# The softmax's division moved from ScalarE to VectorE, the key casts from VectorE to ScalarE

## Time and profile before

| | us |
|---|---|
| time, median of 3 runs (lowest to highest) | 1684.24 (1683.13 to 1685.01) |
| the profiled execution, its own time | 1683.45 |
| span of the profile | 1681.6 |
| PE busy | 1621.8 (96% of the span) |
| DVE busy | 1087.3 (65%) |
| ACT busy | 694.0 (41%) |
| POOL busy | 665.3 (40%) |
| chain that ended last: PE, DVE, ACT | 83%, 6%, 3% |

### The profile page before, as it was taken

The page is one execution under the profiler, slowest core; times in us unless marked ns, Lnnn a source line. Parts: engine busy times, 40 slices in busy tenths (PEclk is TensorE's granted clock), DMA queues, the critical chain, the costliest instruction groups (busy, mean ns, idle before and its releaser), DMA issues.

```text
span 1681.6 us, 21300 instructions
## 1 busy us (share of the span) xinstructions
PE 1621.8 (96%) x8016; PEld 1358.2 (81%) x8016; DVE 1087.3 (65%) x1680; ACT 694.0 (41%) x1083; POOL 665.3 (40%) x470
## 2 busy tenths in 40 slices
PE   4999999999999999999999999999999999999997
PEld 3888888888888878878887878888888888888886
DVE  7649887734777620026606589987656679857977
ACT  2233544235888750021133453354455443433342
POOL 3132222151324243344445188666655513332334
PEclk9999999999999999999999999999999999999998
DMA  8121100111011121111234434555443498868672
GB/s 278 66 60 33 31 26 22 30 51 38 1 51 51 38 64 51 50 50 39 75 116 134 171 118 153 182 198 178 162 142 138 155 344 273 264 187 236 198 221 101
DMA packets 207925, 200.79 MB, mean 119 GB/s; under 512 B 8520, under 2 KB 178760, under 8 KB 205776
## 3 DMA queue, kind: packets, MB, share of 16 engines
q1 hardware_dynamic: 204656, 188.35, 36.0%
q10 hardware_dynamic: 3168, 11.08, 1.7%
HBM read 153.23 MB, written 46.17 MB: 119 GB/s over the span
## 4 chain that ended last, share of the span: by engine, by line
PE 83%; DVE 6%; ACT 3%; POOL 2%; issue 2%; DMA 2%; SPq 1%; ACTq 0%; DVEq 0%; POOLq 0%
PE dense L879 12%; PE dense L869 6%; PE dense L871 6%; PE dense L873 6%; PE dense L1169 3%; PE dense L1171 3%; PE dense L1170 3%; PE dense L1249 3%; PE dense L1251 3%; PE dense L1250 3%; PE mixA L991 2%; PE mixA L1169 2%; PE mixA L1171 2%; PE mixB L1171 2%; PE mixB L1169 2%
## 5 line engine op out<-in xcount | busy, mean ns | idle before, releaser
L879 PE MATMUL dense<-parts 128*128 128x512 f32 x1008 | 246.7, 396 | 1.3 <-ACT page L1327 1.3
L759 POOL CAST parts<-page 128x1024 fp32r<-128x1024 f32 x55 | 60.5, 1100 | 436.2 <-PE dense L873 214.8
L879 PEld LDWEIGHTS dense<-parts 128*128 128x128 f32 x1008 | 184.3, 188 | 36.8 <-POOL parts L762 1.5
L762 POOL TENSOR_TENSOR parts<-page,parts 128x512 fp32r<-128x512 f32 x134 | 192.0, 1453 | 45.1 <-ACT parts L1563 40.7
L869 PE MATMUL dense<-parts 128*128 128x512 f32 x544 | 191.0, 413 | 6.4 <-DVE page L1880 4.8
L871 PE MATMUL dense<-parts 128*128 128x512 f32 x544 | 179.7, 393 | 0.0
L873 PE MATMUL dense<-parts 128*128 128x512 f32 x544 | 179.0, 391 | 0.0
L843 POOL TENSOR_TENSOR parts<-page,parts 128x512 fp32r<-128x512 f32 x52 | 87.0, 1696 | 208.7 <-ACT parts L1683 208.7
L805 POOL TENSOR_TENSOR page<-page 128x512 f32<-128x512 f32 x80 | 122.4, 1530 | 65.7 <-PE dense L1171 25.8
L813 POOL TENSOR_TENSOR parts<-page,parts 128x512 fp32r<-128x512 f32 x80 | 115.7, 1448 | 50.6 <-ACT parts L1610 44.4
L873 PEld LDWEIGHTS dense<-parts 128*128 128x128 f32 x544 | 102.4, 188 | 22.8
(11 more groups left out here) (248 smaller groups left out, 3902.0 us busy)
## 6 DMA issues: line engine op xcount, KB each, us to landing
page<-in_w_ff SPq DMA_DIRECT2D x104, 512.0 KB, 5.9
page<-act_scratch SPq DMA_DIRECT2D x56, 512.0 KB, 5.8
page<-in_w_in SPq DMA_DIRECT2D x90, 256.0 KB, 3.3
act_scratch<-page SPq DMA_DIRECT2D x16, 1024.0 KB, 3.9
act_scratch<-page SPq DMA_DIRECT2D x16, 768.0 KB, 7.2
page<-in_w_o SPq DMA_DIRECT2D x32, 256.0 KB, 3.2
h_scratch<-page ACTq DMA_DIRECT2D x8, 512.0 KB, 2.7
page<-c_scratch SPq DMA_DIRECT2D x8, 512.0 KB, 5.1
```

The source lines that it names most:

```text
L762: ins = nc.gpsimd.tensor_tensor(R(lo, at, HALF), F(raw_page(c), at, HALF), R(hi, at, HALF).bitcast(F32), ALU.subtract)
L879: ins = mm(o, wlo if n == 2 else whi, x_, start=first and n == 0, stop=last and n == 2)
```

```diff
-        k_hi = sem("k_hi")
-        heads_high = lambda hh: NHG + (3 * hh + 3 if hh < 2 else hh + 5)
+        heads_high = lambda hh: NHG + 3 * hh + 3
...
     # PE scores and POOL split_head: the waits for k_hi go
-                if hh >= 2:
-                    pe.wait_ge(k_hi, 2 * hh - 2)
...
     # ACT, step G
-                if 1 <= G < 65:
-                    g = G - 1
-                    x_ = F(score_page(g), 0, (g % 8 + 1) * P)
-                    act.wait_ge(rinv_ready, g + 1)
-                    A(x_, x_, ACT.Identity, scale=rinv[:, g % 2, :]).then_inc(p_scaled, 1)
...
-                if G >= 8 and G % 8 == 1 and G // 8 + 1 < NFX:
-                    head_high(G // 8 + 1, 0)
+                if G >= 8 and 1 <= G % 8 <= 3 and G // 8 + 1 < NFX:
+                    head_high(G // 8 + 1, G % 8 - 1)
...
     # DVE, step G
                     dve.wait_ge(p_ready, g + 1)
-                    if g >= 2:
-                        dve.wait_ge(p_scaled, NHG + g - 1)
                     V.reciprocal(rinv[:, g % 2, :], psm[:, g % 4, :]).then_inc(rinv_ready, 1)
+                    dve.wait_ge(rinv_ready, g + 1)
+                    x_ = F(score_page(g), 0, (g % 8 + 1) * P)
+                    V.tensor_scalar(x_, x_, rinv[:, g % 2, :], None, ALU.mult).then_inc(p_scaled, 1)
...
-                if G >= 8 and G % 8 in (1, 2) and G // 8 + 1 < NFX:
-                    hh = G // 8 + 1
-                    own, other = qk_rows(hh % 2)
-                    dve.wait_ge(fk_ready, hh // 2 + 1)
-                    V.tensor_copy(R(PG_KS[hh % 2])[own if G % 8 == 1 else other, :], F(PG_FK)[own, :]).then_inc(k_hi, 1)
```

More of the change, by code:

```diff
@@ L725, in split_head @@
                 pool.wait_ge(qk_hi, heads_high(hh))
-                if hh >= 2:
-                    pool.wait_ge(k_hi, 2 * hh - 2)
                 if hh == 0:
```

## The result

| | before | after |
|---|---|---|
| time, median of 3 runs (lowest to highest), us | 1684.24 (1683.13 to 1685.01) | 1693.35 (1692.81 to 1694.22) |
| the profiled execution / its span, us | 1683.45 / 1681.6 | 1692.81 / 1690.9 |
| PE, DVE, ACT, POOL busy, us | 1621.8, 1087.3, 694.0, 665.3 | 1624.7, 1116.1, 660.7, 670.7 |

The kernel became slower: ratio 1.0056, 95% interval 1.0039 to 1.0073, 9.1 us by the medians. ACT lost 33 us of work, DVE gained 29, and neither number is the 9 us.

The account below looks back on a forecast made before the run. The prediction took PE to be the bound in the softmax steps; 5 us for the multiplication and 3 us for the key casts, less about 1 us at the stage's end, made +7 us: 1690.5 us, range 1684.5 to 1699.

Parts of the forecast that it names:

- PE is the bound; work that leaves ACT gains almost nothing by itself.: Softmax steps: PE busy 25.47 of 26 us per head, so only a longer chain from exponential to next eviction counts.
- The rival that the time would fall: Softmax steps: ACT, 50 us lighter, starts early enough to hide DVE's extra work; 4 us less, to 1680; faster 0.09.
- The multiplication delays eviction and low parts in the last block of a head, 0.6 us per head, 5 us.: Last block of each head: DVE's multiplication, estimated 0.7 us, precedes the eviction; PE waits some 0.6 us more, 5 us in all.
- a freer ACT cannot help there: Last block of a head: ACT being free earlier gains nothing, as DVE reaches the subtraction only after the eviction.
- The cast ahead of block 2's exponential costs 0.5 us in 6 heads, 3 us.: Step 2 of 6 heads: ACT's 1.05 us key cast delays exponential, eviction and PE's scores; 0.5 us each, 3 us.
- The later key casts still reach POOL with steps to spare.: Key casts moved to ACT: though later, they reach POOL with steps to spare; no cost was counted.
- The end of the stage gives back about 1 us.: Stage's end: one ACT multiplication less ahead of the last casts gives back about 1 us.

## Why the forecast of a slower kernel was right, and where its terms were off

The main cause: moving the work made two links of one chain longer, and PE, which is busy 25.5 of 26 us in a head, waits at the end of that chain. (A head has 8 blocks; heads and blocks are counted from 0.) The chain runs from ACT's exponential over DVE's reciprocal to DVE's eviction of the next scores from PSUM, on which PE's next scores wait. The larger part is the key casts. One stands on ACT ahead of the exponential of block 2, which made DVE idle 1.66 us there in head 5 and lengthens heads 1 to 6, and they release POOL so late that in head 6 an eviction waits 1.32 us for POOL's low parts. With the casts alone moved the kernel took 1690.79 us against 1683.63 us beside it; its last reciprocal was 6.4 us late, against 9.24 us with the whole change. The multiplication stands between reciprocal and eviction, and 8 of its 64 instances meet a POOL subtraction and take 1.3 to 1.7 us instead of 0.29 to 0.75 us; it makes up the other 2.9 us. Two runs with other kernels suggest how these divide: the multiplication alone, with POOL nearly idle, cost 1.3 us, and holding POOL back from the collisions in heads 2 to 5 took 1.6 us off these heads. The split between casts and multiplication depends on the order of counting: the multiplication alone moved cost 7.2 us. The two don't add to 14, because with the casts gone from DVE POOL's subtractions start elsewhere, and the collision that each head had in block 2 (1.40 us instead of 0.42) is gone.

**"PE is the bound; work that leaves ACT gains almost nothing by itself."** Held. ACT's busy time fell from 21.1 to 16.8 us in 26 us, PE's idle time in the softmax steps rose from 4.6 to 9.0 us, and the wait before the product with the values stayed at 4.9 us in all. (The rival that the time would fall took ACT to be 50 us lighter over the stage. That is the multiplications alone; with the casts coming in, ACT was 33 us lighter.)

**"The multiplication delays eviction and low parts in the last block of a head, 0.6 us per head, 5 us."** The mechanism was right, the size twice too large. With the multiplication alone on DVE and POOL nearly idle a head became 0.22 to 0.31 us longer, and the time rose by a factor of 1.0008 (0.9998 to 1.0017). The slack can be read in the last head, before the change and after it: the start of the reciprocal, of the eviction, of the low parts, and PE's product that waits for them.

```profile
594.74 0.16 DVE L2001 RECIPROCAL rinv<-psm 128x1 f32<-128x1 f32 x1 [0.72 <-ACT page L1483]
594.86 1.22 DVE L2013 CUSTOM_DVE_ANT_0 page<-mixA,page 128x1024 f32<-128x1024 f32 x1
...
596.56 1.02 DVE L2028 TENSOR_TENSOR parts<-mixB,parts 128x512 fp32r<-128x512 f32 x2 [0.28 <-ACT parts L1497]
```

```profile
603.66 0.16 DVE L1989 RECIPROCAL rinv<-psm 128x1 f32<-128x1 f32 x1 [0.73 <-ACT page L1478]
603.86 0.69 DVE L1992 TENSOR_SCALAR page<-page,rinv 128x896 f32<-128x896 f32 x1
604.46 1.22 DVE L2004 CUSTOM_DVE_ANT_0 page<-mixA,page 128x1024 f32<-128x1024 f32 x1
...
605.80 1.02 DVE L2019 TENSOR_TENSOR parts<-mixB,parts 128x512 fp32r<-128x512 f32 x2
...
606.88 0.39 PE L1077 MATMUL dense<-parts 128*128 128x256 f32 x1 [1.15 <-DVE parts L2019]
```

The eviction starts 0.80 us behind the reciprocal instead of 0.12, so 0.68 us late. The low parts start 2.14 us behind it instead of 1.82, only 0.32 us late: before, DVE had idled 0.28 us ahead of them for ACT's copy, which stood behind ACT's multiplication. The forecast had said that a freer ACT cannot help there; it did help, by about that idle time. In head 5 too the product began 3.21 us behind that reciprocal instead of 2.89 us, though the idle time recorded ahead of it stayed at 0.5 us. Putting the multiplication behind the eviction left the last head at 0.32 us more than before, and moved PE's waits from the scores (4.4 to 0.9 us) to the product (4.9 to 6.2 us) and the turning (2.4 us). So in this block all of DVE's work up to the low parts is one chain, whatever its order.

**Left out: DVE's multiplication and POOL's subtractions exclude each other.** This made up for the term that was too large. With the multiplication alone moved, the cost was 7.2 us, and 1.3 us once POOL's subtractions were cut to a few columns. In the changed kernel, holding POOL back until block 5 was multiplied took that multiplication from 1.67 to 0.62 us in four heads, and 0.35 to 0.46 us off each head. The Trainium skill states this rule: by "SBUF — State Buffer", section "SBUF: two separate sides", a VectorE instruction in a two-port mode and a GpSimd instruction take a shared port pair for a whole instruction each, and the later one waits. The traces agree in the main: the multiplication that took 1.67 us began 0.03 us behind a POOL subtraction of 1.28 us and ended 0.42 us behind that subtraction's end. (Where POOL was held back, its later start was the semaphore of that kernel and shows nothing of the rule.) That a multiplication by a scalar from SBUF to SBUF runs at double rate in float32 stands in the Trainium skill on the page "VectorE: DVE Perf Modes", in the section "The perf-mode tier table". The trace fits this for a factor per row: 1024 columns took 0.75 us, against 1.22 us for the eviction of as many from PSUM. The trace before the change shows half of what was needed to expect the collision, POOL's 8.7 us of work in each head; DVE's casts took 0.67 to 0.69 us there, and none was lengthened.

**"The cast ahead of block 2's exponential costs 0.5 us in 6 heads, 3 us."** The mechanism was right: with the casts put directly behind the exponential the rise in block 2 fell from 1.2 to 1.35 us to about 0.25 us. The size was low: with the casts alone moved, heads 1 to 5 lost 0.72 to 0.86 us each.

**"The later key casts still reach POOL with steps to spare."** Wrong in head 6. There DVE's eviction of block 5 writes the page of queries that POOL reads for the last head's low parts; it waited 1.32 us in the changed kernel and 1.83 us with the casts alone, and not at all where the casts stood directly behind the exponential or on DVE. The step looked at who needs POOL's result, and not at who waits to reuse what POOL reads. In both kernels POOL had done with that page before the eviction was ready (1.7 us before in the changed kernel); the wait counts the keys' low parts too, which read another page. A wait for the queries' low parts alone was not run. A second follower cost nothing: SP issues the DMA with the next head's row of forget-gate sums behind a weight load that waits for POOL, and with the casts alone moved the first evictions of heads 3 to 7 began 0.04 to 0.14 us after that DMA landed, having waited 0.4 to 2.0 us. Yet their reciprocals came at most 0.07 us later than before, counted from the block ahead.

**"The end of the stage gives back about 1 us."** Held at that place: the loss was 9.24 us at the last reciprocal and 8.42 us at the last product with the values (614.77 against 606.35 us). The two profiled executions still ended 9.3 us apart, so 0.9 us was lost again behind the stage; why is open.

So the sum of 7 us, against 9.1 us measured, was near in part by luck, as its errors offset each other: one term twice too large, one too small by over a third (3 us, where six heads lost some 0.8 us each), and two left out, the collisions with POOL and the eviction's wait for POOL in head 6.

## What to carry to other kernels

Before work moves to another engine, ask which instruction it will stand ahead of and who waits for that one; busy shares (71% for DVE before the change in these heads) don't tell. In these runs a multiplication from SBUF to SBUF on VectorE had GpSimd as a second competitor besides its own queue: look in the timeline for what GpSimd does at that moment, and remember that the instruction that releases GpSimd may itself stand right ahead of the one that collides. When a producer gets later, look also for those who wait to overwrite what its consumer reads, and whether their wait counts more than the page needs.

## What the runs showed of the hardware that was not expected

A multiplication of 384 columns on VectorE took 1.40 us when it began 0.09 us behind the start of a GpSimd subtraction, and 0.42 us in the first and last head; one of 128 columns, the first of the stage, took 1.40 us instead of 0.29 us. The evictions from PSUM were not hit: one of 640 columns inside a stretch of GpSimd subtractions took 0.81 us, the mean of its kind being 0.82 us. An instruction with two tensor inputs from SBUF does not stand in these steps, so it is not tested here.

```profile
538.17 5.60 POOL L735 TENSOR_TENSOR parts<-page,parts 64x512 fp32r<-64x512 f32 x4 [17.32 <-ACT parts L1437]
...
539.67 0.81 DVE L2004 CUSTOM_DVE_ANT_0 page<-mixA,page 128x640 f32<-128x640 f32 x1
```

A GpSimd subtraction of 128 x 512 that met a multiplication became longer in turn: the pair took 2.85 us beside the multiplication of 1.67 us, and 2.55 us where it came behind it.
